# Stage 1 of a hybrid encoder layer: two x tiles loaded into a spare buffer, tables and diagonals on VectorE, z one slot later

## What was changed

The third and fourth tile of x are loaded into two halves of `raw` instead of waiting for `xin`, each as soon as the tile two before it has landed; tiles 5 and 6 then go to `xin` in slots -1 and 0 (before: 1 and 2), and from slot 3 on the loads stand as before. GpSimd's clearing of `raw`'s edges moves behind the scaling of the fourth tile. The four rotary table products move from GpSimd to VectorE's slot 1. The five diagonals move from ScalarE (eight scalings each, slots 1 to 5) to VectorE (one operation each, in slots 2, 3, 3, 4 and 5). The scaling of wz goes from slot 1 to slot 2, and each z unit to the slot behind its old one, the last to slot 17.

```diff
@@ -166,6 +166,8 @@
             wX = sba("wX", [128, 8, 1024], BF16)
             diag = sba("diag", [128, 5, 8, 128], BF16)
             raw = sba("raw", [128, 8, 518], BF16)
+            xin0 = xin + [raw[:].rearrange("p a b -> p (a b)")[:, 2048 * i:2048 * i + 2048].bitcast(F32) for i in range(2)]
+            xin_ = lambda t: xin0[t] if t < 4 else xin[t % 2]
             hT2 = sba("hT2", [128, 8, 1536], BF16)
             wz = sba("wz", [128, 8, 512], BF16)
             wA = sba("wA", [128, 8, 432], BF16)
@@ -208,8 +210,8 @@
             psB = [ps2(f"psB{i}", [128, 512]) for i in range(2)]
             psCT = psV[:].bitcast(BF16)[:, 0:384]
 
-            v_ones, v_rope, a_rope, g_tq, g_pad = sem("v_ones"), sem("v_rope"), sem("a_rope"), sem("g_tq"), sem("g_pad")
-            v_wA, v_wq, v_wz, v_wX, a_diag = sem("v_wA"), sem("v_wq"), sem("v_wz"), sem("v_wX"), sem("a_diag")
+            v_ones, v_rope, a_rope, v_tq, g_pad = sem("v_ones"), sem("v_rope"), sem("a_rope"), sem("v_tq"), sem("g_pad")
+            v_wA, v_wq, v_wz, v_wX, v_diag = sem("v_wA"), sem("v_wq"), sem("v_wz"), sem("v_wX"), sem("v_diag")
             d_wA, d_wq, d_wz, d_wX = sem("d_wA"), sem("d_wq"), sem("d_wz"), [sem("d_wX0"), sem("d_wX1")]
             d_xin = [sem("d_xin0"), sem("d_xin1")]
             a_xs, v_xn, p_xT, a_hT, p_L, a_ls, v_kd, a_cn = (sem("a_xs"), sem("v_xn"), sem("p_xT"), sem("a_hT"), sem("p_L"), sem("a_ls"),
@@ -224,7 +226,7 @@
             RS_MAGIC = float(0x5f375a86 - (1 << 22))
 
             def zi(s):
-                return s - 1 if 0 <= s - 1 < NT else None
+                return s - 2 if 0 <= s - 2 < NT else None
 
             NX = {5: 1, 6: 2, 7: 2, 8: 3, 9: 3, 10: 2, 11: 2, 12: 2, 13: 2, 14: 2, 15: 2, 16: 3, 17: 3, 18: 3}
 
@@ -280,23 +282,16 @@
                 pool_const()
                 G.dma_start(out=wuq[:], in_=w_uq_d.rearrange("(c p) n -> p c n", p=128)).then_inc(d_wq, 16)
                 G.dma_start(out=wukv[:], in_=w_ukv_d).then_inc(d_wq, 16)
-                G.memset(raw[:, :, 0:4], 0.0)
-                G.memset(raw[:, :, 516:518], 0.0).then_inc(g_pad, 1)
                 for i in range(2):
                     G.memset(Qtm[i][:, :, 96:128], 0.0)
                     G.memset(Ktm[i][:, :, 96:128], 0.0)
                 G.memset(Vt[:, :, :, 64:65], 1.0).then_inc(g_ones, 1)
-                G.wait_ge(a_rope, 1)
-                G.wait_ge(d_par, PAR)
-                for half in range(2):
-                    for tab_, col_ in ((tq, B_GQR), (tkk, B_GKR)):
-                        g_ = pbc[:, col_ + 16 * half:col_ + 16 * half + 16]
-                        G.tensor_tensor(tab_[:, 2 * half:2 * half + 2].rearrange("p k c n -> p (k c) n"), sincos.rearrange("p k c n -> p (k c) n"),
-                                        bc(g_, 2 * NT, 1, [128, 2 * NT, 16]), ALU.mult).then_inc(g_tq, 1)
 
             def sp1():
-                for t in range(2):
-                    Y.dma_start(out=xin[t][:], in_=x_d[tk(t), :]).then_inc(d_xin[t], 16)
+                for t in range(4):
+                    if t >= 2:
+                        Y.wait_ge(d_xin[t % 2], 16)
+                    Y.dma_start(out=xin_(t)[:], in_=x_d[tk(t), :]).then_inc(d_xin[t % 2], 16)
                 def c_stores(s):
                     for n in cl(s):
                         g, cc = divmod(n, 8)
@@ -305,11 +300,12 @@
                         Y.dma_start(out=xsc[cc * 128:(cc + 1) * 128, g * 512 - 2 + lo:g * 512 + 510], in_=xst[n % 3][:, lo:512]).then_inc(d_xs[n % 3], 16)
 
                 for s in range(-1, LAST + 2):
-                    t = s + 3
-                    if 2 <= t < NT:
-                        Y.wait_ge(v_xn, t - 1)
-                        Y.wait_ge(a_xs, t - 1)
-                        Y.dma_start(out=xin[t % 2][:], in_=x_d[tk(t), :]).then_inc(d_xin[t % 2], 16)
+                    t = s + 5 if s < 1 else s + 3 if s >= 3 else NT
+                    if 4 <= t < NT:
+                        Y.wait_ge(d_xin[t % 2], 16 * (t // 2))
+                        Y.wait_ge(v_xn, t - 3 if t < 6 else t - 1)
+                        Y.wait_ge(a_xs, t - 3 if t < 6 else t - 1)
+                        Y.dma_start(out=xin_(t)[:], in_=x_d[tk(t), :]).then_inc(d_xin[t % 2], 16)
                     if s > NT:
                         c_stores(s - 1)
                     t = s - 2
@@ -346,7 +342,7 @@
                 def c_unit(n):
                     g, cc = divmod(n, 8)
                     if n == 0:
-                        T.wait_ge(a_diag, 5)
+                        T.wait_ge(v_diag, 5)
                     T.wait_ge(v_raw, n + 1)
                     bank_free("C", n)
                     for k in range(5):
@@ -442,7 +438,7 @@
                             A.wait_ge(v_h, s + 1)
                         if t == 0:
                             A.wait_ge(v_ones, 1)
-                        A.activation(xn[t % 2][:], xin[t % 2][:], AF.Square, scale=D ** -0.5, accum_out=vb[s % 2][:, 0:1]).then_inc(a_xs, 1)
+                        A.activation(xn[t % 2][:], xin_(t)[:], AF.Square, scale=D ** -0.5, accum_out=vb[s % 2][:, 0:1]).then_inc(a_xs, 1)
                         if t == 0:
                             A.wait_ge(v_rope, 1)
                             A.activation(sincos, r1, AF.Sin).then_inc(a_rope, 1)
@@ -456,12 +452,6 @@
                         if t > 0:
                             A.wait_ge(v_redk, t)
                         A.activation(scrk[:], psK[:], AF.Square, scale=96 ** -0.5).then_inc(a_sk, 1)
-                        if s <= 5:
-                            A.wait_ge(g_const, CONST)
-                            for cc in range(8):
-                                col_ = C_CONVW + 8 * (s - 1) + cc
-                                ins = A.mul(diag[:, s - 1, cc, :], ident_b[:], pcol[:, col_:col_ + 1])
-                            ins.then_inc(a_diag, 1)
                     if 0 <= s < NT:
                         A.wait_ge(p_L, s + 1)
                         A.wait_ge(v_h, s + 2)
@@ -551,6 +541,13 @@
                         v_then(V.tensor_scalar(Ak[t % 2][:], vb[s % 2][:, 1:2], EPS, None, ALU.add))
                         V.scalar_tensor_tensor(Bk[:], vl[t % 2][:, 2:3], EPS, Ak[t % 2][:], ALU.add, ALU.mult).then_inc(v_Bk, 1)
                         if s == 1:
+                            V.wait_ge(a_rope, 1)
+                            for half in range(2):
+                                for tab_, col_ in ((tq, B_GQR), (tkk, B_GKR)):
+                                    g_ = pbc[:, col_ + 16 * half:col_ + 16 * half + 16]
+                                    V.tensor_tensor(tab_[:, 2 * half:2 * half + 2].rearrange("p k c n -> p (k c) n"), sincos.rearrange("p k c n -> p (k c) n"),
+                                                    bc(g_, 2 * NT, 1, [128, 2 * NT, 16]), ALU.mult).then_inc(v_tq, 1)
+                        if s == 2:
                             V.wait_ge(d_wz, 128)
                             for dc in range(8):
                                 V.tensor_scalar(wz[:, dc, :], wz[:, dc, :], pcol[:, C_LNMIX + dc:C_LNMIX + dc + 1], None, ALU.mult).then_inc(v_wz, 1)
@@ -558,6 +555,10 @@
                             V.wait_ge(d_wX[s - 4], 64)
                             for dc in range(4 * (s - 4), 4 * (s - 4) + 4):
                                 V.tensor_scalar(wX[:, dc, :], wX[:, dc, :], pcol[:, C_LNMIX + dc:C_LNMIX + dc + 1], None, ALU.mult).then_inc(v_wX, 1)
+                        for k in {2: [0], 3: [1, 2], 4: [3], 5: [4]}.get(s, []):
+                            V.wait_ge(g_const, CONST)
+                            V.tensor_tensor(diag[:, k], bc(ident_b[:], 8, 1, [128, 8, 128]),
+                                            bc(pcol[:, C_CONVW + 8 * k:C_CONVW + 8 * k + 8], 128, 2, [128, 8, 128]), ALU.mult).then_inc(v_diag, 1)
                         V.wait_ge(a_sq, t + 1)
                         V.tensor_reduce(ssq[:], scrq[:].rearrange("p (h d) -> p h d", d=96), AX.X, ALU.add).then_inc(v_redq, 1)
                         V.wait_ge(a_sk, t + 1)
@@ -608,7 +609,7 @@
                         V.tensor_copy(kd[:, s % 4, :], psL[:, 384:432]).then_inc(v_kd, 1)
                     t = s + 2
                     if t < NT:
-                        V.tensor_scalar(xn[t % 2][:], xin[t % 2][:], rb[s % 2][:, 0:1], None, ALU.mult).then_inc(v_xn, 1)
+                        V.tensor_scalar(xn[t % 2][:], xin_(t)[:], rb[s % 2][:, 0:1], None, ALU.mult).then_inc(v_xn, 1)
                     for n in xt(s):
                         raw_evac(n)
 
@@ -623,9 +624,13 @@
                     G.dma_start(out=wz[:, dc, :], in_=w_in_d[dc * 128:(dc + 1) * 128, 416:928]).then_inc(d_wz, 16)
                 for dc in range(8):
                     G.dma_start(out=wX[:, dc, :], in_=w_in_d[dc * 128:(dc + 1) * 128, 928:1952]).then_inc(d_wX[dc // 4], 16)
-                G.wait_ge(g_tq, 4)
+                G.wait_ge(v_tq, 4)
                 for t in range(NT):
                     G.wait_ge(v_kd, t + 1)
+                    if t == 2:
```

(3 more changed lines are left out.)

## The computation

```
h = rms_norm(x, ln_mix_g)                 # x (8, 2048, 1024) f32, one sequence per core
proj = h @ w_in                           # columns: c_q 256, c_kv 128, k_pe 32, z 512, xbc 1024, dt 16
q  = (rms_norm(c_q) @ w_uq)               # 8 heads x 96 (64 plain, 32 rotary)
kv = (rms_norm(c_kv) @ w_ukv)             # 8 heads x (64 key, 64 value); k_pe is shared by the heads
q, k = per-head rms_norm, then rotary on the last 32
attn = rms_norm(softmax(q k^T / sqrt(96)) v)
xbc = silu(depthwise_conv(xbc, conv_w, 5 taps) + conv_b)
y = ssd_scan(forward) + ssd_scan(backward) + d_skip * xs
ssm = grouped_rms_norm(y * silu(z))
x = x + concat(attn, ssm) @ w_out
x = x + square(relu(rms_norm(x) @ w_mlp_up)) @ w_mlp_down
```

## Where the time went without the edit

| | us |
|---|---|
| median of 3 runs | 1085.67 (1084.22 to 1113.46) |
| profiled execution, its own time | 1082.76 |
| its span, slowest core (7) | 1081.7 |
| spans of the cores | 1075.0 to 1081.7 |
| busy on that core: TensorE, VectorE, ScalarE, GpSimd | 948.7, 650.0, 537.6, 474.7 |
| stage 1, from the start to its last convolution | about 236 |

### Its profile

One profiled execution on the slowest core, in us unless ns is written; L12 is line 12 of the kernel. 1 busy time (PEld: TensorE's weight loads), 2 busy tenths in 40 slices (PEclk: granted clock), 3 DMA queues, 4 the chain that ended last, 5 costly groups with the idle time before them and its releaser, 6 DMA issues.

```text
span 1081.7 us, 21594 instructions; the slowest of 8 cores (1075.0 to 1081.7 us)
## 1 busy us (share of the span) xinstructions
PE 948.7 (88%) x6522; PEld 481.1 (44%) x6522; DVE 650.0 (60%) x1232; ACT 537.6 (50%) x844; POOL 474.7 (44%) x599
## 2 busy tenths in 40 slices
PE   1579989988777777777878999999999999999998
PEld 0234444445444444444543544444444444444443
DVE  6677767713879999998974544435252526161607
ACT  1687666558887977887884652121212020202030
POOL 8354433423966776675750014242414151515050
PEclk9989999989998988898998999999999999999999
DMA  9964663529023223423449417222222212120007
GB/s 139 181 125 102 144 135 69 92 75 225 21 70 94 81 92 83 124 89 80 99 106 183 124 52 118 39 40 40 39 39 35 44 26 47 23 48 15 1 12 300
DMA packets 105231, 93.36 MB, mean 86 GB/s; under 512 B 69280, under 2 KB 88096, under 8 KB 105120
## 3 DMA queue, kind: packets, MB, share of 16 engines
q1 hardware_dynamic: 86608, 68.42, 25.2%
q0 software_dynamic: 18512, 23.56, 14.4%
HBM read 84.98 MB, written 14.81 MB: 92 GB/s over the span
## 4 chain that ended last, share of the span: by engine, by line
PE 62%; DVE 13%; issue 9%; ACT 6%; DMA 4%; SPq 3%; POOL 3%; DVEq 1%; ACTq 0%; POOLq 0%
PE p_ps_o L1350 20%; PE p_ps_u L1223 12%; PE p_ps_t L1223 9%; ACT s_PT L988 4%; PE p_ps_l L811 4%; PE p_psB L343 3%; PE p_psB L353 2%; PE p_ps_o L1263 2%; PE p_ps_o L1265 2%; PE p_ps_o L823 2%; DVE s_zu L1056 1%; PE p_psQ L384 1%; DVE s_zu L1049 1%; DMA s_wz<-w_in 1%; SPq L799 1%
## 5 line engine op out<-in xcount | busy, mean ns | idle before, releaser
L1364 DVE TENSOR_TENSOR s_x<-s_x,p_ps_o 128x512 f32<-128x512 f32 x256 | 175.6, 687 | 248.8 <-PE p_ps_o L1350 248.4
L988 ACT ACTIVATE s_PT<-p_ps_l 128x1024 bf16<-128x1024 f32 x256 | 249.7, 1021 | 26.0 <-PE p_ps_l L811 24.7
L1350 PE MATMUL p_ps_o<-s_wdn,s_actT 128*128 128x512 bf16 x1024 | 222.3, 379 | 0.0
L1237 POOL TENSOR_TENSOR s_actT<-s_rl 128x512 bf16<-128x512 bf16 x128 | 133.0, 1039 | 191.6 <-ACT s_rl L1230 187.0
L811 PE MATMUL p_ps_l<-s_QT,s_KT 96*128 96x512 bf16 x512 | 169.1, 415 | 54.5 <-ACT s_PT L988 49.8
L1230 ACT ACTIVATE s_rl<-p_ps_u 128x512 bf16<-128x512 f32 x72 | 42.9, 596 | 265.4 <-PE p_ps_u L1223 260.1
L1350 PEld LDWEIGHTS p_ps_o<-s_wdn,s_actT 128*128 128x128 bf16 x1024 | 100.0, 98 | 121.0
L823 PEld LDWEIGHTS p_ps_o<-s_Vt,s_PT 128*128 128x128 bf16 x2048 | 105.0, 103 | 73.2 <-issue 22.0
L1223 PE MATMUL p_ps_u<-s_hT,s_wup 128*128 128x512 bf16 x576 | 130.8, 379 | 0.0
L823 PE MATMUL p_ps_o<-s_Vt,s_PT 128*128 128x65 bf16 x2048 | 112.2, 200 | 0.7 <-ACT s_PT L988 0.7
L1223 PE MATMUL p_ps_t<-s_hT,s_wup 128*128 128x512 bf16 x448 | 101.3, 379 | 0.0
(11 more groups left out here) (205 smaller groups left out, 1437.7 us busy)
## 6 DMA issues: line engine op xcount, KB each, us to landing
s_accb<-accd SPq DMA_DIRECT2D x32, 512.0 KB, 4.1
s_xin<-x SPq DMA_DIRECT2D x16, 512.0 KB, 4.4
s_xt<-x SPq DMA_DIRECT2D x16, 512.0 KB, 3.7
s_wup<-w_up POOLq DMA_DIRECT2D x8, 1024.0 KB, 8.7
s_wdn<-w_dn POOLq DMA_DIRECT2D x8, 1024.0 KB, 8.0
out<-s_x SPq DMA_DIRECT2D x16, 512.0 KB, 2.7
xsc<-s_xst SPq DMA_DIRECT2D x24, 128.0 KB, 2.9
s_wX<-w_in POOLq DMA_DIRECT2D x8, 256.0 KB, 18.7
```

What stands on the lines that cost most here:

```text
L988: A.activation(PT[i % NPT][:], ps_l[i % NPL][:], AF.Exp, scale=96 ** -0.5).then_inc(a_E, 1)
L1237: G.tensor_tensor(actT[:, fc, tb_ * 512:(tb_ + 1) * 512], rl[iu % 2][:], rl[iu % 2][:], ALU.mult).then_inc(g_act, 1)
L1350: ins = T.matmul(psD[n % 4], lhsT=actT[:, fc, tk(t)], rhs=wdn[sl][:, fc, cs], start=fc == 0, stop=fc == 3)
L1364: V.tensor_tensor(x1[:, t, cs], x1[:, t, cs], psD[n % 4], ALU.add).then_inc(v_acc, 1)
```

## Expected

Early stage 1 was taken as bound by loads at the very start, then by a chain through TensorE, ScalarE and VectorE, no engine full. 7 - 1 - 2.2 - 1.7, about 2 us, took 1085.7 to 1083.5 us, range 1079 to 1088.

## Measured

Change in run time: -0.38%.

The changed kernel took 1080.98 us (median; 1085.67 before), a ratio of 0.9962 with a 95% interval of 0.9945 to 0.9979: 4.1 us less (2.3 to 6.0). A second, larger set of runs of the same kernel, beside the kernel before on one chip, gave 0.9985 (0.9973 to 0.9998): 1.6 us less (0.2 to 2.9). (Single executions that fell in the chip's slower state are left out of both ratios, not of the medians, which stand 4.7 us apart.) 1083.5 us was forecast, 2.2 less than before.

A forecast was written before the change was run, and what follows sets the result against it.

The forecast's parts named there:

- The gain at the start: Start of stage 1: third tile asked for near 10 us, latents near 24 instead of 30.6; gain 6 to 8, say 7 us.
- 1 for wz: Slot after wz's old one: two extra x tiles ahead of wz may bring it at 38 or later, wanted near 37; 1 us lost.
- The early loads hold up wA: Strongest slower case: early x tiles delay wA and wz, most of the 7 us goes, extra costs stay; 1088 us.
- The tables off GpSimd: Start of stage 1: VectorE's 18-number operation took 1.10 us under GpSimd's tables; without them the first scaled tile comes some 4 us sooner.
- VectorE's extra work: VectorE in stage 1: diagonals at 1.1 us each overfill waits by 0.9, 0.7 and 0.4, tables by 0.2; 2.2 us given back.
- ScalarE's freed time gives nothing: ScalarE in stage 1: the freed 2.4 us a slot is off the chain and gains nothing.
- z a slot later: End of stage 1: one more z unit, 1.73 us, behind the last tile, where TensorE runs without a gap; 1.7 us lost.
- the sum of 2 us: Whole kernel: 7 - 1 - 2.2 - 1.7, about 2 us gained; everything behind stage 1 just starts that much sooner.

## Looking back

### Why the forecast was right in its sum, and which of its steps were off

**Main cause.** The time of a slot is the start of q's scaling on VectorE, and stage 1 ends where VectorE first reads TensorE's sums in stage 2, both as means of the eight cores and, for the two kernels, of two profiles each. Two arrivals bounded the same slot, slot 1, and the change took away both: the fourth tile of x and wz. That brings slot 1 4.7 us sooner (42.8 to 38.1). VectorE's added work, the diagonals above all, then takes back 3.4 us in slots 2 to 5, and what stays, with a shorter slot 12 and a later last z unit, is a stage 1 that ends 1.4 us sooner (243.54 to 242.16). The larger set of runs shows 1.6 us less (ratio 0.9985, 0.9973 to 0.9998). The first set's 4.1 us (2.3 to 6.0) is more than stage 1 explains; the two sets overlap between 2.3 and 2.9 us, and whether anything beyond the 1.4 us is real stays open. The profiles show no cause for more: behind stage 1 the mean core took 834.8 and 834.6 us in the two profiles of the change and 835.5 and 832.1 in the two of before.

**The gain at the start, forecast as 7 us less 1 for wz: 4.7.** The start of this step was right and its path was not. The forecast traced the gain to the third tile, which ScalarE had awaited for 6.83 us before it copied the latents (q's, k's and v's narrow inputs). That part worked: on core 7, the core shown, the latents were copied at 24.6 instead of 30.6. But VectorE, which moves them on, had become the limit. It waits for wA until 20.2, scales it, and then has hardly a pause until the latents' turn at 30.4; before, that turn was at 33.4. So that link won 3.0 us and not 7. The changed kernel's row:

```profile
30.43 0.35 DVE L532 COPY s_cT<-p_psV 128x384 bf16<-128x384 bf16 x1
```

The rest came from a link that the forecast left out. In slot 1 of the kernel before, the two timelines of core 7 read:

```profile
34.64 1.06 ACT L445 ACTIVATE s_xn<-s_xin 128x1024 bf16<-128x1024 f32 x1 [0.94 <-DMA s_xin<-x]
35.60 0.19 ACT L445 ACTIVATION_READ_ACCUMULATOR s_xn<-s_xin 128x1 f32 x1
35.70 0.79 ACT L454 ACTIVATE s_scrq<-p_psQ 128x768 bf16<-128x768 f32 x1
```

```profile
33.44 0.35 DVE L542 COPY s_cT<-p_psV 128x384 bf16<-128x384 bf16 x1
...
36.80 0.95 DVE L562 TENSOR_REDUCE s_ssq<-s_scrq 128x8 f32<-128x768 bf16 x1
```

The fourth tile holds up the square of q on ScalarE, and wz, scaled at 34.69, holds up the sums on VectorE; both end within 0.4 us of each other, and neither wait, 0.94 and 0.52 us, shows what the other hides. (In the mean of the cores they are 2.7 and 1.4 us.) With the early loads alone the kernel took as long as before (ratio 1.0012): VectorE then waited 4.2 us for wz. With z and wz moved alone it took as long too (0.9997): ScalarE then waited for the fourth tile until 36.5, on core 7. With all but the early loads slot 1 came 3.1 us sooner (39.7), with everything 4.7. So the tables' move, once wz was out of the slot, was worth more there than the early loads: slot 1 stood at 43.8 with z and wz moved alone, at 39.7 with tables and diagonals moved too (the first diagonal comes in slot 2), and at 38.1 with the loads as well.

**The early loads hold up wA: named, but not priced.** Without the early loads wA was scaled from 16.9 on, with them from 19.5 and 19.9. With the tables still on GpSimd this would have cost nothing: with the loads moved alone, VectorE was held until 19.5 anyway and never waited for wA. The forecast knew that the engines for loads were full, gave 1 us for wz and none for wA. In fact wz, wanted at 41, was no longer awaited in its new slot, and wA was, for 3.1 to 3.4 us in the mean (0.7 without the early loads). On core 7 the last of wA's nine loads took 14.1 us from issue to landing with the early loads, and 10.5 without. The Trainium skill, "DMA: Bandwidth & Descriptors", section "Issuing engines are not separate DMA queues", says that whichever engine sends for them, the transfers run on the same 16 DMA engines and interleave. The trace agrees: wA, sent for by GpSimd, came 2.6 to 3.0 us later with two tiles of 512 KB sent for by SyncE beside it.

**The tables off GpSimd: right in kind, a little too large.** VectorE's small operations fell from 1.10 to 0.18 us, and the first tile was scaled 3.2 us sooner in the mean (18.9 to 15.7; 4 forecast). VectorE and GpSimd in the kernel before, core 7:

```profile
14.67 1.12 DVE L584 TENSOR_TENSOR s_tb<-s_tb,s_hb 128x18 f32<-128x18 f32 x1
15.89 1.11 DVE L585 SCALAR_TENSOR_TENSOR s_rb<-s_tb,s_rb 128x18 f32<-128x18 f32 x1
```

```profile
14.50 1.25 POOL L294 TENSOR_TENSOR s_tkk<-s_qtmp,s_pbc 128x512 f32<-128x512 f32 x1
15.71 1.25 POOL L294 TENSOR_TENSOR s_tq<-s_qtmp,s_pbc 128x512 f32<-128x512 f32 x1
```

The Trainium skill, "SBUF — State Buffer", section "🔬 SBUF: two separate sides", describes a pair of ports that VectorE and GpSimd share as an exclusive lock: for a VectorE operation with two inputs in SBUF, whichever engine starts first has the pair for its whole instruction. The trace agrees: before, four of VectorE's operations in a row began and ended at the pace of GpSimd's, of 1.25 us each, and took 0.18 us once GpSimd was done.

**VectorE's extra work, forecast as 2.2 us given back: 3.4.** The mechanism was right and the slots show it: with the diagonals alone put back on ScalarE, the way from slot 1 to slot 5 fell from 44.6 to 41.4 us, stage 1 ended 3.8 us sooner than in the change, and the kernel took 1079.62 us (ratio to before 0.996, 0.9943 to 0.9977). That this kernel is also faster than the change by its time is not shown: they were not run side by side, and the change's two sets gave 0.9962 and 0.9985. The forecast expected slots 2 to 5 to grow by 0.9, nothing, 0.7 and 0.4 us (and slot 1 by 0.2 for the tables); they grew by 1.5, 0.5, 0.8 and 0.7. It priced a diagonal at 1.1 us from an operation with half its elements (0.68 us); it took 1.2 to 1.3. It also took the slot with two diagonals (2.62 us) to fit in a wait of 2.37, and the scaling of wz stretched from 2.19 to 2.60 us in its new slot, where GpSimd's work for the first tile runs beside it. A lower TensorE clock is not what made these slots longer: from 38 to 84 us the granted clock was 0.80 and 0.79 of full in the change (mean of the cores) and 0.85 and 0.84 before, but with z and wz moved alone it was 0.78, and the way from slot 1 to slot 5 took 41.2 us. That ScalarE's freed time gives nothing fits: with the diagonals on ScalarE these slots took 41.4 us, against 41.0 and 41.3 before. A kernel with the diagonals on neither engine was not tried.

**z a slot later, forecast as a loss of 1.7 us: about even.** The last z unit does stand on the chain with 1.73 us. But the chain before was not without a gap, as the forecast had read it: in the tail TensorE waited for a buffer that ScalarE was emptying. That wait of 0.98 us stands on all eight cores in both profiles of before, and on none with z a slot later, when the last units fall on other buffers. TensorE's last matmuls of stage 1, core 4, timelines of the kernel before and of the changed one:

```profile
225.81 2.33 PE L353 MATMUL p_psB<-s_raw,s_diag 128*128 128x512 bf16 x10
229.13 1.15 PE L421 MATMUL p_psB<-s_raw,s_diag 128*128 128x2 bf16 x40 [0.98 <-ACT s_xst L430]
```

```profile
229.53 1.25 PE L349 MATMUL p_psQ<-s_raw,s_diag 128*128 128x512 bf16 x5
230.61 1.15 PE L417 MATMUL p_psB<-s_raw,s_diag 128*128 128x2 bf16 x40
```

So from slot 16 to the end the change takes 34.9 and 35.0 us against 34.5 and 34.2, 0.6 more (34.5 with z and wz moved alone). And slot 12, the way from slot 11's scaling of q near 153 us to its own near 165, got shorter by 1.3 us: it took 12.8, 12.8 and 12.7 us in the three profiles with z in its old place, and 11.4, 11.4, 11.3, 11.6 and 11.6 in the five with z a slot later, the last of them the kernel before with z and wz alone moved. Another 0.4 us went in slots 13 to 16 (43.7 us against 43.3), but not by z's place: with z and wz moved alone, and with the diagonals put back on ScalarE, they took 43.3. Why they take longer with the diagonals on VectorE is not known. Waits of ScalarE and TensorE, kernel before, core 7, 140 to 172 us:

```profile
ACT s_xst L430 <- PE p_psB L353: 3.9, 4, 2.1
ACT s_xst L430 <- DMA xsc<-s_xst: 3.2, 1, 3.2
PE p_psB L353 <- ACT s_xst L430: 3.0, 2, 2.8
```

ScalarE waits 3.2 us for a store to free its buffer, and TensorE for ScalarE. In the changed kernel the longest such wait of ScalarE on this core is 1.8 us. In each profile of before, two cores took 14.6 to 14.9 us for this slot, and on just these the granted clock from 152 to 166 us was 0.88 of full; on the other six it was 1.00, and the slot took 11.7 to 13.5 us. With z a slot later the clock was 1.00 there on all cores. So on those two cores a lower clock belongs to the loss, and whether it follows from TensorE's wait was not tried. That z's place is what shortens this slot is shown; by which of the moved stores or buffers was not tried.

So the sum of 2 us came near 1.6 in part by luck: two terms came out worse than forecast (4.7 won for 6, 3.4 lost for 2.2), one gain was not seen at all (1.1 won between slot 5 and slot 12), and one loss was put too high (1.0 lost behind slot 12 for 1.7).

### What to carry to other kernels

A short wait in the profile is only the part that nothing else hides. Before an early load is credited with a gain, list every arrival that the same slot needs, with the time at which each is used: here wz and the fourth tile of x were used within 1 us of each other, and moving the loads alone, or z and wz alone, gave nothing. When the DMA engines are full, ask which loads in flight the early one will share them with, and check their consumers first. And work moved off an engine that is not on the chain, into the waits of the one that is, costs whatever overfills each wait: five operations of 1.2 to 1.3 us, moved off an engine where their work cost nothing that the slots show, took back 3.2 of 4.7 us.

### What the runs showed of the hardware that was not expected

- Two loads of 512 KB by SyncE's queue held up nine small ones by GpSimd's queue, sent 4 to 9 us before them on core 7, by 2.6 to 3.0 us (wA scaled from 19.5 and 19.9 us on instead of 16.9, in the mean of the cores). Most of it fell on the last of the nine, which took 14.1 us to land instead of 10.5 on core 7; the median of the other eight was 9.2 and 8.6.
- One operation that multiplies a repeated 128x128 bf16 matrix by per-column f32 factors, 1024 elements a lane, took 1.21 to 1.31 us on VectorE, where eight scalings of 128 elements took 2.44 us on ScalarE.
- In a slot where TensorE waited for ScalarE, and ScalarE for a store, the granted clock from 152 to 166 us was 0.88 of full on exactly the two cores of each profile of before that lost most there, and 1.00 on the others.
- The part of the program behind stage 1, the same instructions in both kernels, took 832.1 to 835.5 us in the mean of eight cores in their four profiles, and up to 837.2 in those of the other kernels: the spread is more than the change is worth.
